# A decoder step's two memory attentions in one stage, with the sample's keys laid out on the host and fetched during a projection

### What is the reference?

```python
MEM_LEN, MEM_HEADS, MEM_HEAD_DIM = 256, 4, 128

def mem_kv(mem, g, w_mk, w_mv):
    m = rms_norm(mem, g)
    return ((m @ w_mk).reshape(B, M, MEM_HEADS, MEM_HEAD_DIM), (m @ w_mv).reshape(B, M, MEM_HEADS, MEM_HEAD_DIM))

def mem_attend(x, mk, mv, g, w_mq, w_mo):
    q = (rms_norm(x, g) @ w_mq).reshape(B, T, MEM_HEADS, MEM_HEAD_DIM)
    s = jnp.einsum('bthd,bmhd->bhtm', q, mk.astype(q.dtype)).astype(F32) * (MEM_HEAD_DIM ** -0.5)
    p = jax.nn.softmax(s, axis=-1).astype(q.dtype)
    o = jnp.einsum('bhtm,bmhd->bthd', p, mv.astype(q.dtype)).reshape(B, T, MEM_W)
    return o @ w_mo

mk, mv = mem_kv(mem_prompt, norm_mem_kv[l], w_mk[l], w_mv[l])
hp = hp + mem_attend(hp, mk, mv, norm_mem_q[l], w_mq[l], w_mo[l])
hs = hs + mem_attend(hs, cache_mem_k[l], cache_mem_v[l], norm_mem_q[l], w_mq[l], w_mo[l])
```

### Which lines change?

Five things are changed.

1. The stores of `mk` and `mv` are no stage of their own; SP issues them in `norm_transposed` of x, behind the load of the gains (`extra=store`), and waits for them in the attention stage.
2. The cached keys arrive from the host as (head dimension, head, memory token), so no transpose is needed. All 4 MB of keys (`ks`, 4 DMAs) and 4 MB of values (`vs`, 8 DMAs) have buffers of their own. SP issues the 12 DMAs in the `w_mq` projection, behind its two weight chunks.
3. The factor 128^-0.5 goes into the copy of the queries (one multiply in place of a copy), so ACT no longer scales the maxima, nor the sample's scores.
4. One stage, `memory_attention`, does both attentions. The prompt's rounds go head by head. PE issues scores four rounds ahead; exp runs two ahead of the copy; DVE divides the probabilities before they are turned; the value product is one per head with 512 moving columns (`values`), with its output already turned, so `om` and `turn_tokens` are gone. In rounds 0 to 7 PE also does one sequence's sample scores each, in rounds 8 to 11 the sample's softmax is passed along, in rounds 12 to 15 PE does two sequences' sample values each. `values` stands in rounds 5, 9 and 13 and at the end.
5. `linear()` writes its loop out where `pool_work` is given, which is the "nat" projection alone.

The diff, cut (the same replacement of `Fori` stands in SP's part and in `drain`; `sample_scores`, `sample_turn` and `sample_values` hold the old matmuls):

```diff
+def rounds(eng, first, last, written_out):
+
+    if written_out:
+        yield from range(first, last)
+    else:
+        with eng.Fori(first, last) as it:
+            yield it
...
-            with pe.Fori(0, chunks // 2) as it:
+            for it in rounds(pe, 0, chunks // 2, pool_work):
...
+        stored, k_in, v_in = (ctx.enter_context(nc.semaphore(g.unique(n))) for n in ("mem_stored", "mem_k_in", "mem_v_in"))
...
-            with stage(g, "stored") as (block, stored):
-                @block.sync
-                def _(sp):
-                    for out, src in ((d["p_mem_k"], mk), (d["p_mem_v"], mv)):
-                        sp.dma_start(out.rearrange("l b (t p) h e -> p (l b) t (h e)", p=P)[:, ds(l, 1), :, :]
-                                     .rearrange("p a t n -> p (a t) n"), src[:]).then_inc(stored, 16)
-                    sp.wait_ge(stored, 32)
-        norm_transposed(g, g.x, NT, d["norm_mem_q"].rearrange("l (k p) -> p l k", p=P)[:, ds(l, 1), :], g.ht)
+
+        def store(eng, kind):
+            if kind == "sync":
+                for out, src in ((d["p_mem_k"], mk), (d["p_mem_v"], mv)):
+                    eng.dma_start(out.rearrange("l b (t p) h e -> p (l b) t (h e)", p=P)[:, ds(l, 1), :, :]
+                                  .rearrange("p a t n -> p (a t) n"), src[:]).then_inc(stored, 16)
+        norm_transposed(g, g.x, NT, d["norm_mem_q"].rearrange("l (k p) -> p l k", p=P)[:, ds(l, 1), :], g.ht, extra=store)
...
+        ks = sb("mem_ks", P, B, MH, MEM)
+        vs = sb("mem_vs", P, B, MT_, MW)
...
+        def ahead(eng, kind):
+            if kind == "sync":
+                for b in range(0, B, 2):
+                    eng.dma_start(ks[:, b:b + 2].rearrange("p b h m -> p b (h m)"),
+                                  d["cache_mem_k"].rearrange("l b p x -> p (l b) x")[:, ds(l * B + b, 2), :]).then_inc(k_in, 16)
+                for b in range(B):
+                    eng.dma_start(vs[:, b], d["cache_mem_v"].rearrange("l b (t p) h e -> p (l b) t (h e)", p=P)
+                                  [:, ds(l * B + b, 1), :, :].rearrange("p a t n -> p (a t) n")).then_inc(v_in, 16)
...
+        def evac(kind, m, out):
+            q = halves(qT[:, ds(m, 1), :])
+            if kind == "vector":
+                return nc.vector.tensor_scalar(q, out, MD ** -0.5, None, ALU.mult)
+            return nc.scalar.mul(q, out, MD ** -0.5)
+        channel_major(g, "mq", weight_rows(d["w_mq"], l, 0, KD, 0, 256), g.ht, KD, 256, 2, evac, ahead=ahead)
+        memory_attention(g, qT, omT, mk, mv, ks, vs, stored, k_in, v_in)
+        for x in (stored, k_in, v_in):
+            nc.sync.sem_clear(x)
...
+                last.then_inc(k_turned, 1)
+                pe.wait_ge(k_back, 1)
+
+                def scores(i):
+                    h, t = i // TT, i % TT
+                    nc.tensor.matmul(g.ps[:, i % 4, 0:MEM], qT[:, h, t * P:(t + 1) * P], mkT[:, h, :],
+                                     start=True, stop=True).then_inc(multiplied, 1)
+
+                def values(h):
+                    pe.wait_ge(p_back, (h + 1) * TT)
+                    if h:
+                        pe.wait_ge(om_out, h)
...
+                def sample_scores(b):
+                    if b == 0:
+                        pe.wait_ge(qz_ready, 1)
+                        pe.wait_ge(k_in, 16 * B // 2)
...
+                def sample_values(b):
+                    if b == 0:
+                        pe.wait_ge(s_back, 1)
+                        pe.wait_ge(v_in, 16 * B)
...
+                for i in range(LEAD):
+                    scores(i)
+                for i in range(NI):
+                    pe.wait_ge(normed, i + 1)
+                    if i >= 2:
+                        pe.wait_ge(p_back, i - 1)
+                    for k in range(MT_):
+                        last = nc.tensor.transpose(g.ps[:, 4 + i % 2, k * P:(k + 1) * P], pr[:, i % 3, k * P:(k + 1) * P], g.ident)
+                    last.then_inc(p_turned, 1)
+                    if i + LEAD < NI:
+                        scores(i + LEAD)
+                    if i % TT == 1 and i > TT:
+                        values(i // TT - 1)
+                    if i < DOTS:
+                        sample_scores(i)
+                    elif i == 11:
+                        sample_turn()
+                    elif i >= 12:
+                        sample_values(2 * (i - 12))
+                        sample_values(2 * (i - 12) + 1)
+                values(MH - 1)
...
+                def shift(i):
+                    dve.wait_ge(multiplied, i + 1)
+                    nc.vector.tensor_reduce(nm[:, i:i + 1], g.ps[:, i % 4, 0:MEM], AX.X, ALU.max, negate=True).then_inc(maxed, 1)
+
+                def divide(i):
+                    dve.wait_ge(exped, i + 1)
+                    step(nc.vector.reciprocal(sums[:, i:i + 1], sums[:, i:i + 1]))
+                    nc.vector.tensor_scalar(pr[:, i % 3, :], pr[:, i % 3, :], sums[:, i:i + 1], None, ALU.mult).then_inc(normed, 1)
+
+                def take(h):
+                    dve.wait_ge(ready, h + 1)
+                    nc.vector.tensor_copy(omT[:, h, 0:T], g.ps[:, 6, :]).then_inc(om_out, 1)
+                shift(0)
+                shift(1)
+                for i in range(NI):
+                    if i + 2 < NI:
+                        shift(i + 2)
+                    divide(i)
+                    if i % TT == 2 and i > TT:
+                        take(i // TT - 1)
+                    if i == DOTS:
+                        dve.wait_ge(dotted, 1)
+                        nc.vector.tensor_reduce(small[:, 0:1], g.ps[0:N, 7, 0:MEM], AX.X, ALU.max, negate=True).then_inc(s_maxed, 1)
+                    if i == DOTS + 2:
+                        dve.wait_ge(s_exped, 1)
+                        step(nc.vector.reciprocal(small[:, 2:3], small[:, 1:2]))
+                        nc.vector.tensor_scalar(sc[:], sc[:], small[:, 2:3], None, ALU.mult).then_inc(s_normed, 1)
+                    if i == DOTS + 3:
+                        dve.wait_ge(s_turned, 1)
+                        nc.vector.tensor_copy(spT[:].rearrange("p t n -> p (t n)"), g.ps[:, 7, 0:MT_ * N]).then_inc(s_back, 1)
+                take(MH - 1)
+                dve.wait_ge(s_ready, 1)
+                nc.vector.tensor_copy(omT[:, :, T:TOK], g.ps[:, 7, MEM:MEM + N].rearrange("p (b h) -> p h b", b=B))
...
+                def exp(i):
+                    act.wait_ge(maxed, i + 1)
+                    if i >= 3:
+                        act.wait_ge(p_turned, i - 2)
+                    nc.scalar.activation(pr[:, i % 3, :], g.ps[:, i % 4, 0:MEM], ACT.Exp, bias=nm[:, i:i + 1],
+                                         accum_out=sums[:, i:i + 1]).then_inc(exped, 1)
...
+                def back(i):
+                    h, t = i // TT, i % TT
+                    act.wait_ge(p_turned, i + 1)
+                    if t == 0 and h >= 2:
+                        act.wait_ge(ready, h - 1)
+                    nc.scalar.copy(pT[:, h % 2, :, t, :], g.ps[:, 4 + i % 2, 0:MEM].rearrange("p (k n) -> p k n", k=MT_)
+                                   ).then_inc(p_back, 1)
+                exp(0)
+                exp(1)
+                for i in range(NI):
+                    if i + 2 < NI:
+                        exp(i + 2)
+                    back(i)
+                    if i == DOTS:
+                        act.wait_ge(s_maxed, 1)
+                        nc.scalar.activation(sc[:], g.ps[0:N, 7, 0:MEM], ACT.Exp, bias=small[:, 0:1],
+                                             accum_out=small[:, 1:2]).then_inc(s_exped, 1)
...
+    arrays["cache_mem_k"] = np.ascontiguousarray(
+        arrays["cache_mem_k"].transpose(0, 1, 4, 3, 2)).reshape(DEPTH, B, MD, MH * MEM)
```

219 lines of the change are left out of this document (55 added, 164 removed).

### What did one profiled run look like?

One profiled execution on the slowest core, in us unless ns is written; L12 is line 12 of the kernel. 1 busy time (PEld: TensorE's weight loads), 2 busy tenths in 40 slices (PEclk: granted clock), 3 DMA queues, 4 the chain that ended last, 5 costly groups with the idle time before them and its releaser, 6 DMA issues. The chain is left out here.

```text
span 6156.9 us, 68908 instructions
## 1 busy us (share of the span) xinstructions
PE 5326.1 (87%) x24230; PEld 4188.2 (68%) x24230; DVE 2887.7 (47%) x6588; ACT 1397.7 (23%) x2228; POOL 377.2 (6%) x406
## 2 busy tenths in 40 slices
PE   7697577679999999999876975776799999999997
PEld 4466444558788888888744774445587888888886
DVE  0477441111577884444305774311126778744443
ACT  1021020211233333222200201102112333332222
POOL 6110010000000000000060101000000000000000
PEclk9898678879999999999988986788799999999999
DMA  3220111132544456555321201111234445465553
GB/s 109 58 58 1 32 33 51 45 116 77 171 141 143 165 190 226 191 192 194 128 92 54 58 1 38 40 48 55 100 106 156 139 136 189 184 217 194 194 194 122
DMA packets 353392, 713.78 MB, mean 116 GB/s; under 512 B 58105, under 2 KB 172618, under 8 KB 350474
## 3 DMA queue, kind: packets, MB, share of 16 engines
q1 hardware_dynamic: 334794, 605.92, 29.9%
q10 hardware_dynamic: 2304, 67.11, 2.5%
...
...
## 5 line engine op out<-in xcount | busy, mean ns | idle before, releaser
L2637 PE MATMUL ps<-hh,uh 128*128 128x512 f32 x2048 | 827.8, 404 | 0.0
L2637 PE MATMUL ps<-hh,ul 128*128 128x512 f32 x2048 | 803.4, 392 | 0.0
L2637 PE MATMUL ps<-hl,uh 128*128 128x512 f32 x2048 | 801.6, 391 | 0.0
L2519 DVE TENSOR_TENSOR vl<-vraw,vh 128x1024 fp32r<-128x1024 f32 x256 | 313.6, 1225 | 756.8 <-ACT vh L2617 756.7
L2722 PE MATMUL ps<-vh,zh 128*128 128x512 f32 x2048 | 632.1, 390 | 7.1 <-DVE zl L2522 7.1
L2722 PE MATMUL ps<-vh,zl 128*128 128x512 f32 x2048 | 631.4, 389 | 0.0
L2722 PE MATMUL ps<-vl,zh 128*128 128x512 f32 x2048 | 631.3, 389 | 0.0
L2617 ACT CAST vh<-vraw 128x1024 fp32r<-128x1024 f32 x256 | 270.0, 1055 | 957.0 <-PE ps L2722 932.8
L2347 DVE TENSOR_TENSOR ul<-raw,uh 128x1024 fp32r<-128x1024 f32 x256 | 313.1, 1224 | 355.7 <-PE ps L2637 352.8
L2722 PEld LDWEIGHTS ps<-vh,zh 128*128 128x128 f32 x2048 | 385.2, 188 | 87.9 <-issue 7.9
L2637 PEld LDWEIGHTS ps<-hh,ul 128*128 128x128 f32 x2048 | 386.8, 189 | 83.8
...
## 6 DMA issues: line engine op xcount, KB each, us to landing
raw<-peer_ut SPq DMA_DIRECT2D x256, 512.0 KB, 3.6
vraw<-peer_v SPq DMA_DIRECT2D x256, 512.0 KB, 3.3
acts<-ht SPq DMA_DIRECT2D x256, 256.0 KB, 2.2
...
acts<-acts SPq DMA_DIRECT2D x256, 256.0 KB, 3.5
...
```

What stands on the lines that cost most here:

```text
L2519: nc.vector.tensor_tensor(vlow[:, w, :], vraw[:, w % 2, :], value(vhigh[:, w, :]), ALU.subtract).then_inc(v_low, 1)
L2637: last = nc.tensor.matmul(g.ps[:, A_BANK + slot % 2, :], u, h2[y][:, k, :], start=(k == 0 and m == 0), stop=(k == KD - 1 and m == 2))
```

### What were the times without the change?

| | us |
|---|---|
| median of 3 runs | 6152.51 |
| lowest and highest | 6147.16, 6159.02 |
| the profiled execution | 6158.94 |
| its span, first to last instruction | 6156.9 |
| PE busy in the span | 5326.1 (87%) |
| DVE busy | 2887.7 (47%) |
| ACT busy | 1397.7 (23%) |
| granted TensorE clock, mean of the span | 0.912 |

### What was predicted before the run?

Memory attention was taken as a chain of short waits, its value part bound by weight loads at the low clock. Attention 41.5 plus stores 5.0 gave 46.5 us per layer, 93 in all: 6152.5 to 6059.5, rounded 6060; range 6028 to 6078.

### What happened to the run time?

New time over old: 0.985, so faster.

The changed kernel takes 6060.2 us (median of 4 runs, 6052.7 to 6071.6) where the kernel before took 6153.4 (median of 4, 6147.2 to 6159.0) on the same chip: a ratio of 0.985, 95% interval 0.983 to 0.987, 93 us less. The forecast was 6060, with 93 us less. The profiled execution took 6059.5 us, its span is 6057.4.

The account below looks back on a forecast made before the run.

Parts of the forecast that it names:

- Stores: Ahead of the memory query norm: without the stores' own stage, work starts 1.1 us after the mv copy, saving 5.0 us.
- Start: Head of the attention stage: table load hidden, PE's eight scores at the low clock finish last, round 0 at 1187.5.
- Rounds 0 to 7: Prompt rounds with sample scores: PE bound at 2.54 us a round, 23.1 us with values and 1 us low clock.
- Rounds 8 to 11: Prompt rounds with the sample's softmax: DVE 5.9 us, PE 5.0, plus 2 for waits; 8.0 us, ends 6 and 10.
- Rounds 12 to 15: Prompt rounds with 128 one-column sample value instructions: mostly at 1.2 GHz, 34 us, between 18.7 and 37.3.
- The end: Clearing the attention stage's additional semaphores at its end: 0.2 us, bounded by 0 and 1.
- The query projection: The w_mq stage, where the 12 new loads are issued: 35 us of projection hide them, cost taken as 0.
- (a): Rival, rounds 12 to 15: the clock stays high, 15.3 us less per layer, 6029; chance 14%.
- (b): Rival: low clock from round 8 on and softmax passes taking 10 us, or late keys; up to 6080; chance 11%.
- (c): Rival: the written-out "nat" loop also shortens the POOL drain, say to half, 5.5 us per layer, 6049; chance 7%.
- (d): Rival: hand-overs, not PE, bind the merged stage, rounds keeping 2.07 us plus sample work; 16 per layer, 6092; chance 6%.
- (e): Rival: slower than before, the prefetch misses its cover and PE waits for keys in round 0; 6184 at 60 GB/s; 2%.

Follow-up runs that it names:

- e3_stores: Changed kernel with the stores of the prompt's memory keys and values back in their own stage, which waits for them; 6065.3 us in one execution.
- e1_wide: Changed kernel with the sample's value product moving 128 value columns over 32-column zero-padded probability weights, plus one transpose; 6035.0 us, ratio 0.981.
- e2_gate: Changed kernel with SP issuing the 12 key and value loads only once the second w_mq chunk has landed; 6058.0 us, ratio 0.984.
- e7_late: Changed kernel with the 12 key and value loads moved from the w_mq stage to the head of the attention stage; 6080.6 us, ratio 0.988.
- e11_nolead: e4_serial without its look-ahead: scores one round ahead in place of four, maximum and exp none in place of two; 6108.9 us in one execution.
- e4_serial: Changed kernel with the sample's steps taken out of the prompt rounds and put behind them in the same stage; 6061.7 us, ratio 0.984.

### Why was the prediction right?

The forecast was the likeliest case, its sum 93 us, the medians differ by 93 and the two memory parts by 92.4. That is closer than its steps deserve: some terms were missed, and the misses cancel.

- **Stores.** Predicted 5.0; in the trace 6.08 - 0.96 = 5.1 in both layers, and undone in e3_stores. Right.
- **Start.** (The sum as written, 1183.8 and twice 2.04, gives 1187.9 and not 1187.5.) Round 0 came 5.7 us after the last query copy, not 6.9. The step that failed is the clock: eight score instructions took 1.99 us at 1.00, where 2.04 for four had been read from the old trace. So PE was done first and waited 0.55 us for DVE's division ahead of round 0, where the prediction had DVE ready before PE. The table load is hidden as predicted.
- **Rounds 0 to 7.** 22.9 us against 23.1, but made otherwise: 2.65 us a round and not 2.54, and no low stretch at the start. PE is the bound, with no gap.
- **Rounds 8 to 11.** 8.2 against 8.0. PE works 5.25 us where 5.0 stood, and waits for DVE the other 2.95.
- **Rounds 12 to 15.** 34.5 against 34, at 0.50 from 1219 on. The argument (side with the old row, not with the idea that a full engine runs fast) holds in the layers of after. The five layers with 68.4 us show that "may lift the clock for a while again" was real too: by them the term would be some 31 us, and that the layers measured here were of the other kind is luck. e1_wide shows what is lost.
- **The end.** Predicted 0.2 with a bound of 1; 1.4 measured. This bound was wrong. The whole old stage end of 1.0 us was taken for a ceiling, though a row with five clears says nothing of nineteen. It is the worst-sized term.
- **The query projection.** Given 0, it took 2.1 and 2.3 us more. The prefetch is not the cause (e2_gate, e7_late), so that step stands. What the term left out are 1.0 us of a later first product and 0.9 of a later rise of the clock. Their cause is open: that the stage now starts 6 us sooner is not it, since e3_stores undoes that and has 38.5 us.
- **The norm ahead of it** went from 18.1 to 17.1 us between its first work and the `w_mq` issue: 1.0 gained that no step had. 0.6 of it are lost again in e3_stores.

Layer 1: 5.1 + 1.0 - 2.1 + 42.7 - 1.4 + 1.6 (from the issue of `w_mo` to the next gains) = 46.9, where 46.5 stood. Layer 2: 5.1 + 1.0 - 2.3 + 43.4 - 1.4 - 0.3 = 45.5.

The rivals: (a) did not happen and has its price, 14.9 a layer. (b) fell: the clock was 1.00 in rounds 8 to 11, these took 8.2 us and not 10, and no keys were late; the low clock from round 12 is the forecast's own. (c) fell. (d), that hand-overs bind the stage, fell in the trace, and e11_nolead shows how near it was: without the look-ahead it is what happens. (e) was never close, and its rule that every us costs a us is a little mild: with the loads issued 37 us later, 8.2 and 7.4 us of wait cost 9.8 and 10.5, in part because the clock falls in the wait.

What the prediction told least well is where the gain comes from. It spoke of rounds that carry prompt and sample work together. e4_serial has none of that and is as fast as the changed kernel.

### What carries over to other kernels?

An interleaving is worth what it fills. Before crediting it, work out what each part would take alone once its own look-ahead is right: here a prompt part of its own took 18 us less and a sample part with prepared keys and early loads 25 less, which is the whole gain of the stage; the mixing added nothing but, in some layers, 3 to 4 us by the clock. Look at a low granted clock under a busy engine as a cost of its own: a product with its small side as weights and its long side moving was as many instructions and 11 to 15 us a layer less. And price a stage's end by its semaphores, not by another stage's end.

### What did the runs show of the chip?

- With runs of one-column products PE is busy 31.16 of 31.20 us at 1.2 GHz; with 32 columns moving the clock still falls to 0.50, with 128 it stays at 1.00, with weights of 32 or 128 columns alike (what the columns hold was not varied by itself).
- The same code has two outcomes by the clock, 68.4 and 72.2 us of attention, depending on whether 2.4 GHz returns after one wide product.
- With PE idle 1.7 us in each round of 2.6 us the clock falls to 0.50 (e11_nolead), and a wait of 8.2 us for keys leaves the scores behind it at 3.42 us in place of 1.91 (e7_late).
- 20 unused semaphores in a stage cost 1.1 us at its end.
- `ACT_TABLE_LOAD` does not stand behind the wait of the exp that needs it: it ran at 1182.03 in the changed kernel, while PE still made the scores.
- POOL's drain behind 98 gathers takes 10.4 to 12.2 us in the two layers of all 13 traces, whatever form the projection beside them has.
